# Bringing the last expert job's rows back to their tokens with a selection matrix on TensorE

**Trace summary.** How to read it: one execution, slowest core, us unless ns; L and a number is a source line. 1 busy time by engine, 2 the same in 40 slices (tenths; PEclk the granted TensorE clock), 3 DMA queues, 4 the chain that set the end, 5 groups by cost and what they waited for, 6 DMA issues and landing times.

```text
span 1756.6 us, 43019 instructions
## 1 busy us (share of the span) xinstructions
PE 1684.3 (96%) x19692; PEld 1121.6 (64%) x19692; DVE 640.7 (36%) x1170; ACT 331.9 (19%) x542; POOL 97.9 (6%) x148
## 2 busy tenths in 40 slices
PE   6999998989999999989999999999999999999994
PEld 6966766989999999969435344353443534467342
DVE  4537667568555348556421110101101111010121
ACT  3213343033433235443100000000000000000001
POOL 0027400000000000000000000000000000010100
PEclk9999998899999999999899999999999999999997
DMA  9243830036544435174999999999999999999994
GB/s 280 79 132 99 243 78 2 3 109 190 163 144 145 146 98 171 46 239 135 377 412 417 415 417 417 414 417 415 417 417 406 418 407 411 417 396 417 391 414 149
DMA packets 173690, 477.03 MB, mean 272 GB/s; under 512 B 31291, under 2 KB 115805, under 8 KB 142613
## 3 DMA queue, kind: packets, MB, share of 16 engines
q1 hardware_dynamic: 169038, 459.87, 69.2%
q0 software_dynamic: 4272, 14.36, 2.5%
q10 hardware_dynamic: 198, 0.05, 0.0%
HBM read 461.54 MB, written 15.83 MB: 272 GB/s over the span
## 4 chain that ended last, share of the span: by engine, by line
PE 54%; DVE 1%; DMA 0%; ACT 0%; issue 0%; SPq 0%; POOL 0%; POOLq 0%; ACTq 0%; DVEq 0%
PE bank L2718 50%; PE bank L330 1%; PE bank L331 1%; PE bank L332 1%; PE bank L2569 0%; PE bank L2692 0%; DMA ring<-y_rows_dram,y_index 0%; PE bank L2655 0%; PE bank L2584 0%; PE bank L2648 0%; PE bank L2588 0%; PE bank L2603 0%; PE bank L2686 0%; PE bank L2576 0%; DVE mixT L2874 0%
## 5 line engine op out<-in xcount | busy, mean ns | idle before, releaser
L2718 PE MATMUL bank<-ring,x 128*32 128x512 f32 (+1 forms) x6144 | 586.9, 540 | 0.0
L2718 PEld LDWEIGHTS bank<-ring,x 128*32 128x32 f32 x6144 | 213.4, 110 | 342.0 <-issue 334.1
L2718 PE MATMUL bank<-ring,hid 128*32 128x256 f32 x5376 | 292.3, 379 | 0.0
L2718 PEld LDWEIGHTS bank<-ring,hid 128*32 128x32 f32 x5376 | 182.3, 110 | 109.9 <-issue 2.9
L330 PE MATMUL bank<-x_hi,w_hi 128*128 128x320 f32 (+1 forms) x488 | 152.5, 313 | 0.0
L331 PE MATMUL bank<-x_lo,w_hi 128*128 128x320 f32 (+1 forms) x488 | 151.4, 310 | 0.0
L332 PE MATMUL bank<-x_hi,w_lo 128*128 128x320 f32 (+1 forms) x488 | 151.4, 310 | 0.0
L2186 DVE TENSOR_TENSOR w_lo<-ring,w_hi 128x2048 fp32r<-128x2048 f32 (+2 forms) x51 | 112.5, 2208 | 96.8 <-ACT w_hi L2108 96.5
L3071 DVE TENSOR_TENSOR hrow<-sil,bank 128x512 f32<-128x512 f32 (+1 forms) x48 | 26.9, 616 | 298.3 <-PE bank L2718 298.3
L2108 ACT ACTIVATE w_hi<-ring 128x2048 fp32r<-128x2048 f32 (+2 forms) x51 | 94.0, 1846 | 128.2 <-PE bank L332 125.8
L2843 ACT ACTIVATE sil<-bank 128x512 f32<-128x512 f32 (+1 forms) x48 | 22.6, 544 | 450.5 <-PE bank L2718 450.5
(11 more groups left out here) (583 smaller groups left out, 2115.2 us busy)
## 6 DMA issues: line engine op xcount, KB each, us to landing
ring<-in_moe_w_gu SPq DMA_DIRECT2D x128, 1024.0 KB
ring<-in_moe_w_down SPq DMA_DIRECT2D x112, 1024.0 KB
ring<-in_moe_w_gu SPq DMA_DIRECT2D x128, 768.0 KB
ring<-in_ffn_w_gu_even SPq DMA_DIRECT2D x44, 512.0 KB, 4.7
ring<-in_w_in_odd SPq DMA_DIRECT2D x12, 1024.0 KB, 5.3
ring<-in_ffn_w_down_even SPq DMA_DIRECT2D x10, 1024.0 KB, 5.5
proj_ring<-in_w_in_even SPq DMA_DIRECT2D x9, 1024.0 KB, 8.1
pages<-in_cache_mla SPq DMA_DIRECT2D x56, 144.0 KB
```

Of the source, the lines that this page charges most:

```text
L2718: mm = t.matmul(ps[banks[g3]][SL * y:SL * y + SL, 0:w], act[:, g3, k, :], m_ring[:, slot, at + y * w:at + (y + 1) * w], start=start, stop= ...
```

**Starting point.**

| what | before |
| --- | --- |
| time, median of 3 runs (lowest to highest) | 1756.69 us (1755.68 to 1757.36) |
| the profiled execution's own time; its span | 1758.38 us; 1756.6 us |
| granted TensorE clock, mean | 0.981 |
| TensorE matmuls busy | 1684.3 us (96%) |
| VectorE busy; ScalarE busy | 640.7 us (36%); 331.9 us (19%) |
| expert matmuls of gate and up; of down (line 2718) | 586.9 us; 292.3 us |
| last expert matmul ends | 1733.10 us |
| moved over the span | 477.03 MB, mean 272 GB/s |

**Computes.**

```python
def swiglu(x, w_gu, w_down):
    gate, up = jnp.split(x @ w_gu, 2, axis=-1)
    return (jax.nn.silu(gate) * up) @ w_down

def moe_ffn(h, router, w_gu, w_down):            # 8 experts, hidden width 3584
    ...
    top_v, top_i = lax.top_k(logits, TOP_K)      # TOP_K = 2
    gates = jax.nn.softmax(top_v, axis=-1)
    comb = jnp.einsum('nk,nke->ne', gates, jax.nn.one_hot(top_i, N_EXPERTS, dtype=jnp.float32)).astype(h.dtype)
    out = jnp.zeros_like(xf)
    for e in range(N_EXPERTS):
        out = out + comb[:, e:e + 1] * swiglu(xf, w_gu[e], w_down[e])
    return out.reshape(B, T, D)

def odd_layer(x, S0, p):
    ...
    x = x + moe_ffn(rmsnorm(x, p['norm_ffn']), p['router'], p['moe_gu'], p['moe_down'])
    return x, S

    y_prompt = rmsnorm(hp, final_norm)           # the end of reference()
    y_sample = rmsnorm(hs, final_norm)
```

**Change tried.** The last job's `Y` is no longer stored. After the loop TensorE multiplies a selection matrix (`sel_last`: row of the job by token, one where `y_token` names the token) with `Y`, for each tile of tokens, straight into four banks, from which VectorE adds it to the tokens' rows. Both gathers of the stored rows (`y_index` columns 0 and 1) now happen inside the loop, after the previous job's rows are stored; VectorE adds them before the last job's rows are there, and multiplies the second by a flag (0 where that row belongs to the last job). `y_last` has its own buffer; the final norm's gain moves from a buffer of its own, loaded early, into the weight ring, loaded once all pieces are used.

```diff
-            gain_row = sbuf(mo, "gain_row", [P, D])
...
-            fin = sbuf(mo, "fin", [P, 8])
+            fin = sbuf(mo, "fin", [P, 12])
+            y_token = sbuf(mo, "y_token", [P, SG])
+            y_last = sbuf(mo, "y_last", [P, 3, D])
...
+            gain_row = m_ring[:, :, :].rearrange("p s n -> p (s n)")[:, 0:D]
+            sel_last = hrow[:, 0:SG * TOK].rearrange("p (g t) -> p g t", g=SG)
+            tokens4 = sil[:, 0, 0:TOK]
+            LAST_BANKS = [(0, 1, 3, 4), (5, 6, 7, 2), (0, 1, 3, 4)]
...
 # SyncE
-                        sp.dma_start(gain_row[:, :], A["final_norm"].rearrange("(o d) -> o d", o=1).to_broadcast([P, D])).then_inc(gain_in, 16)
...
-                        sp.wait_ge(y_ready, sp.snap(SG * rest + SG * STATIC))
-                        sp.wait_ge(first_in, sp.snap(48 * rest + 48))
-                        y_store(sp.snap(rest + (STATIC - 1)))
+                        sp.wait_ge(used, sp.snap(M_PIECES * rest + (M_PIECES * STATIC + NSM)))
+                        sp.dma_start(gain_row, A["final_norm"].rearrange("(o d) -> o d", o=1).to_broadcast([P, D])).then_inc(gain_in, 16)
...
 # GpSimd
-                        def first_rows():
+                        def stored_rows():
 
                             for i, (lo, r) in enumerate(TILES):
                                 g.indirect_dma_start(y_first[i][0:r, :], None, y_dram[:, :], bass.IndirectOffsetOnAxis(y_index[0:r, i, 0:1], 0)).then_inc(first_in, 16)
+                                g.indirect_dma_start(y_last[0:r, i, :], None, y_dram[:, :], bass.IndirectOffsetOnAxis(y_index[0:r, i, 1:2], 0)).then_inc(first_in, 16)
...
-                        first_rows()
+                        g.sem_inc(rows_read, 48)
                         with g.Fori(0, rest) as j:
                             fetch_job(j, STATIC)
-                            g.wait_ge(first_in, 48 * j + 48)
                             g.wait_ge(y_out, 64 * j + 64 * STATIC)
                             g.sem_inc(fetches, 1)
-                            first_rows()
-                        g.wait_ge(y_out, g.snap(64 * rest + 64 * STATIC))
-                        g.sem_inc(fetches, 1)
-                        for i, (lo, r) in enumerate(TILES):
-                            g.indirect_dma_start(y_last[0:r, i, :], None, y_dram[:, :], bass.IndirectOffsetOnAxis(y_index[0:r, i, 1:2], 0)).then_inc(last_in[i], 16)
+                            stored_rows()
+                            g.wait_ge(first_in, 96 * j + 96)
+                            g.sem_inc(rows_read, 48)
...
 # TensorE
+                        t.wait_ge(last_sel, 1)
+                        for i, (lo, r) in enumerate(TILES):
+                            if i == 2:
+                                t.wait_ge(f_added, 1)
+                            for n, s_ in enumerate((2, 0, 1)):
+                                if i == 0:
+                                    t.wait_ge(y_ready, t.snap(SG * rest + (SG * STATIC - 2 + n)))
+                                for y in range(4):
+                                    mm = t.matmul(ps[LAST_BANKS[i][y]][0:r, 0:256], sel_last[SL * y:SL * y + SL, s_, lo:lo + r], Y[SL * y:SL * y + SL, s_, :],
+                                                  start=(n == 0), stop=(n == 2), tile_position=(SL * y, 0))
+                            mm.then_inc(last_full, 1)
...
 # VectorE
-                        v.wait_ge(first_in, v.snap(48 * rest + 48))
+                        v.wait_ge(first_in, v.snap(96 * rest))
                         for i, (lo, r) in enumerate(TILES):
-                            last = v.tensor_tensor(row[0:r, i, :], row[0:r, i, :], y_first[i][0:r, :], ALU.add)
+                            dv(v, v.tensor_tensor(row[0:r, i, :], row[0:r, i, :], y_first[i][0:r, :], ALU.add))
+                        for i, (lo, r) in enumerate(TILES):
+                            dv(v, v.scalar_tensor_tensor(out=row[0:r, i, :], in0=y_last[0:r, i, :], scalar=fin[0:r, 8 + i:9 + i], in1=row[0:r, i, :],
+                                                         op0=ALU.mult, op1=ALU.add))
+                        for lo in range(0, TOK, CAP):
+                            n = min(CAP, TOK - lo)
+                            last = v.tensor_scalar(tokens4[:, lo:lo + n], C("slots")[:, 0:n], 4.0, float(4 * lo), ALU.mult, ALU.add)
                         dv(v, last)
-                        v.wait_ge(gain_in, 16)
+                        for s_ in range(SG):
+                            last = v.tensor_scalar(sel_last[:, s_, :], tokens4, y_token[:, s_:s_ + 1], None, ALU.is_equal)
+                        last.then_inc(last_sel, 1)
 
                         def last_added(i):
 
                             r = TILES[i][1]
-                            v.wait_ge(last_in[i], 16)
-                            v.tensor_tensor(row[0:r, i, :], row[0:r, i, :], y_last[0:r, i, :], ALU.add).then_inc(f_added, 1)
+                            v.wait_ge(last_full, i + 1)
+                            for at, bank, n in ((0, 0, 2), (2, 3, 2)) if i != 1 else ((0, 5, 3), (3, 2, 1)):
+                                cols = slice(256 * at, 256 * (at + n))
+                                ins = v.tensor_tensor(row[0:r, i, cols].rearrange("p (b d) -> p b d", b=n), row[0:r, i, cols].rearrange("p (b d) -> p b d", b=n),
+                                                      banks[0:r, bank:bank + n, 0:256], ALU.add)
+                            ins.then_inc(f_added, 1)
...
+                            if i == 0:
+                                v.wait_ge(gain_in, 16)
                             v.scalar_tensor_tensor(out=row[0:r, i, :], in0=row[0:r, i, :], scalar=fin[0:r, 3 + i:4 + i], in1=gain_row[0:r, :], op0=ALU.mult, op1=ALU.mult).then_inc(f_out, 1)
```

More of the change, by code:

```diff
@@ L2356, in model @@
                 sem(f"fin_{x}") for x in ("residual_full", "residual_taken", "gates_kept", "gain_in", "index_ready", "y_out", "first_in", "added", "squared", "root", "rms", "rows_out", "later_rows_finite"))
-            last_in = [sem(f"moe_last_in{n}") for n in range(3)]
+            last_sel, last_full, rows_read = sem("moe_last_sel"), sem("moe_last_full"), sem("moe_rows_read")
             y_dram = nc.dram_tensor("y_rows_dram", [(STATIC + 7) * CAP, D], F32).ap()
@@ L2361, in model @@
             y_first = [flat_x[:, 0:D], flat_x[:, D:2 * D], y_first2[:, 0:D]]
-            y_last = m_ring[:, :, :].rearrange("p s n -> p (s n)")[:, 0:3 * D].rearrange("p (i d) -> p i d", i=3)
+            gain_row = m_ring[:, :, :].rearrange("p s n -> p (s n)")[:, 0:D]
+            sel_last = hrow[:, 0:SG * TOK].rearrange("p (g t) -> p g t", g=SG)
+            tokens4 = sil[:, 0, 0:TOK]
+            LAST_BANKS = [(0, 1, 3, 4), (5, 6, 7, 2), (0, 1, 3, 4)]
             squares = m_ring[:, :, :].rearrange("p s n -> p (s n)")[:, 3 * D:4 * D]
@@ L2494, in load_job @@
                                     if not isinstance(j, int):
-                                        sp.wait_ge(first_in, 48 * j + 48)
+                                        sp.wait_ge(rows_read, 48 * j + 48)
                                     y_store(j - 1 if isinstance(j, int) else j + (base - 1))
@@ L2983, in _ @@
                         dv(v, v.tensor_scalar(njobs[0:1, 0:1], r_order[0:1, 23:24], float(NE - STATIC), None, ALU.add))
+                        dv(v, v.tensor_scalar(fin[:, 6:7], r_order[:, 23:24], float(NE - 1), float(CAP), ALU.add, ALU.mult))
                         dv(v, v.tensor_tensor(r_order, r_order, r_over, ALU.mult))
@@ L3034, in row_numbers @@
                                 dv(v, v.tensor_tensor(two_[:, :, 0], two_[:, :, 0], two_[:, :, 1], ALU.subtract))
+                                v.tensor_scalar(fin[0:rows, 8 + tiles.start:8 + tiles.stop], two_[:, :, 1], fin[0:rows, 6:7], None, ALU.is_lt)
                                 v.tensor_scalar(y_index[0:rows, tiles, :], two_, 0.0, None, ALU.add).then_inc(index_ready, 1)
@@ L3080, in hidden_job @@
                                 v.wait_ge(y_ready, count(SG, 0))
+                            v.tensor_copy(y_token[:, :], listed[:, :, 0])
                             v.tensor_copy(y_gate[:, :], listed[:, :, 1]).then_inc(gate_free, 1)
```

**Predicted.** TensorE was taken to bound the kernel up to the last expert matmul, with only the tail shortened: first addition 7.8 us earlier, then 7.6 us instead of 8.57, ending about 8.7 us earlier; predicted 1748.0 us, between 1745.6 and 1751.6.

**After the run.** Faster: a run takes 0.52% less time than it did.

| what | before | after |
| --- | --- | --- |
| time, median of 20 runs (lowest to highest) | 1757.39 us (1752.9 to 1803.53) | 1747.89 us (1744.09 to 1756.63) |
| ratio after to before, 95% interval | | 0.9948 (0.9935 to 0.9962) |
| the profiled execution's own time; its span | 1758.38 us; 1756.6 us | 1748.23 us; 1746.3 us |
| granted TensorE clock, mean | 0.981 | 0.984 |

The account below looks back on a forecast made before the run.

Parts of the forecast that it names:

- First addition 7.8 us earlier: Tail after the last Y: selection matmuls replace store and gather, 1.0 us instead of 8.82, first addition near 1735.6.
- From the first addition to the last scaling 7.6 us in place of 8.57: End of the tail: without waits for later gathers, but with second and third tile's matmuls between, some 7.6 us.
- An addition from the banks costs as much as one from SBUF: VectorE's additions in the tail: reading the selected rows from the banks was taken as costing the same.
- The added VectorE work stays hidden: Before the first addition: some 9.5 us of additions, flags and selection rows fit in VectorE's 37.41 us idle.
- The moved gathers stay hidden: Last job: gathers begun by 1657.8 land within 13.7 us, 60 us before needed; the two jobs' transfers only change places.
- The gain's load may cost up to 1 us: After the last matmul: load starts near 1733.4, takes 4 to 6 us on empty queues, wanted near 1738.7.
- The opposite outcome that was named: Gain's load still takes 23.7 us, first scaling at 1757, end near 1766 us; slower as a whole was given 0.04.

**Why the prediction was right, and which terms were off.**

The main cause of the gain is the removed trip through memory. Before, a store and a gather stood between the last Y and its first use, 8.82 us in which VectorE waited; with the selection on TensorE the same stretch takes 0.97 us. With the selection alone undone, and everything else of the change kept, the kernel took 1757.33 us, level with before (ratio 1.0005, interval 0.9986 to 1.0025). With the last Y stored, loaded back by plain transfers and then selected by the same matmuls, it took 1758.41 us: so it is the trip, not GpSimd's gather by index, that cost the time. (The trip itself was 7.51 us there; the matmuls behind it ran at a granted clock of 0.50 and added to the loss.) With the store alone put back as a wait, about half of the gain was lost (1752.66 us).

The prediction was 1748.0 us, in 1745.6 to 1751.6; 1747.89 us was measured. By its steps:

- First addition 7.8 us earlier, with 1.0 us for what TensorE still has to do after Y: the numbers came out, 7.85 and 0.97 us, but the working behind the 1.0 did not, so that its closeness is partly luck. The prediction priced a matmul of 32x128 by 256 columns at 374 ns; that is one record of the profile, and each float32 matmul shows as two. It had eight of the first tile's twelve matmuls run while ScalarE writes Y, and 0.5 to 1.5 us left for the last four. In the trace half of the first tile's records had begun by Y's end; the last four matmuls began 0.29 us after it, behind the others, and took 0.61 us.
- From the first addition to the last scaling 7.6 us in place of 8.57: right in direction, off in size; it took 7.24 us. The later gathers' waits are gone, and the second tile's matmuls ran while VectorE did the first addition, so it did the two additions back to back in 2.58 us. The 8.57 was itself on the long side: the kernel before, traced again, took 7.82 us.
- An addition from the banks costs as much as one from SBUF: nearly; 1.29 us a tile against 1.23.
- The added VectorE work stays hidden: right. With the first rows' additions, which the kernel before has too, it took 9.1 us and ended 23.76 us before the first addition from the banks.
- The moved gathers stay hidden: right, though one took 19.1 us to land where 13.7 was reckoned, and the margin was some 22 us and not 60: VectorE takes the rows from 1701.42 on.
- The gain's load may cost up to 1 us, by an estimate of 4 to 6 us on empty queues: too cautious. It landed in 3.3 us, some 2 us before it was wanted, and cost nothing. The opposite outcome that was named, this load taking 23.7 us again and the kernel ending near 1766 us, didn't come.
- A step that wasn't reckoned with: the selection matmuls were priced at the full clock. That held, at 1.00 behind a pause of 0.75 us between the experts and the selection. With the store put back as a wait, TensorE paused for 3.40 us, the granted clock fell to 0.50, and the tail lost another 0.93 us.

The single traces differ by 10.3 us, more than the change gives: 0.85 us of that was a delay in the seventh job of the first trace, of unknown cause and absent when the kernel before was traced again (109.61 us in place of 110.46), and 0.18 us arose before the experts.

**What to carry to other kernels.**

At a kernel's end, where nothing is left to overlap, a store of 384 KB and the read-back cost some 8 us here (7.51 by plain loads, 8.82 with the gather); rows that are still in SBUF can be permuted by a 0/1 matrix on TensorE, whose matrix is built early on an idle engine, and go straight from the banks into the next addition. Everything that doesn't depend on the last result (other contributions, indices, flags) belongs ahead of it; but look at what has to be loaded late in exchange, and price it on the queues as they are then. To find a gain of half a per cent in traces, cut both at the same events: the spans of two executions of one kernel lay 6.0 us apart (1756.6 and 1750.6), which is most of the gain looked for. And trace the kernel before twice: a part of what one pair of traces showed as gain was chance.

**What the runs showed of the hardware.**

- TensorE's clock fell to 0.50 (1.2 GHz) in the matmuls that followed a pause of 3.40 us, and was at 0.50 from the first after 8.94 us; behind a pause of 0.75 us it stayed at 1.00. The first tile's twelve selection matmuls took 1.62 us at the full clock (partly waiting for Y) and 3.01 us at the lower.
- A float32 matmul of 32x128 by 256 columns shows as two records of 374 ns at the full clock. Four row tiles ran side by side: their records began within 0.02 us of each other, and the next four 0.22 us later at the full clock and 0.43 us later at the lower.
- The same load of 512 KB took 23.7 us to land among the weights (DMA share 1.01 there) and 3.3 to 3.9 us with no weights in flight.
- The stretch before the experts isn't steady: ScalarE's first scaling of the first Y began between 956.17 and 968.51 us in the traces of these kernels, which do the same work up to there but for the gain's early load in the kernel before and a few small VectorE operations. Two traces of the kernel before alone have it 4.56 us apart (960.73 and 956.17). Where that comes from stays open.
